# A decoder trunk on eight cores: planned slack for the loads of the memory rows and the gating weights

### What is the reference?

```python
for l in range(DEPTH):                                   # DEPTH = 2, S = 2048, D = 1024
    proj = rmsnorm(x, norm_mix_g[l]) @ w_in[l]
    y_a = pool_mixer(proj[a]) @ w_branch_a[l]
    y_b = forgetting_attention(q, k, v, logf) @ w_branch_b[l]       # 8 heads, causal
    y_c = spatial_gating(gelu(proj[c]), norm_g, sgu_w[l], sgu_b[l]) @ w_branch_c[l]
    x = x + merged(gates, y_a, y_b, y_c) @ w_out[l]
    kv = rmsnorm(mem, norm_mem_g[l]) @ w_xkv[l]                     # mem: 256 rows
    x = x + cross_attention(rmsnorm(x) @ w_xq[l], kv) @ w_xo[l]
    x = x + square(relu(rmsnorm(x) @ w_ff1[l])) @ w_ff2[l]
return rmsnorm(x, final_norm_g)

# in spatial_gating: w = sgu_w * causal; mixed = w @ rmsnorm(v) + b
```

### What does the change do?

A DMA operation gets a parameter `slack`, in nanoseconds, which the planner adds to the moment at which its model says the transfer has landed. The loads of the memory rows get 60000, those of the gating weights 15000, all others 0. Nothing else is changed: the same operations, buffers and waits, in an order of the engines that is planned anew.

```diff
@@ Prog.order
             if op.dma:
                 bus = max(bus, now + cost) + op.nbytes / 260.0
-                done = max(bus + 1500, now + cost + 4000)
+                done = max(bus + 1500, now + cost + 4000) + op.lat
             else:
                 done = now + cost + op.lat
@@ build
-        def dma(eng, out, in_, writes, reads, nbytes, group=None):
-            P.add(eng, [lambda h: h.dma_start(out=out, in_=in_)], writes, reads, 900 if eng == "pool" else 60, dma=True,
-                  group=group, nbytes=nbytes)
+        def dma(eng, out, in_, writes, reads, nbytes, group=None, slack=0):
+            P.add(eng, [lambda h: h.dma_start(out=out, in_=in_)], writes, reads, 900 if eng == "pool" else 60, lat=slack,
+                  dma=True, group=group, nbytes=nbytes)
@@ gating
-                        dma("sp", t_[:, 0:128].ap, sgu_wT[l, g], [t_[:, 0:128]], start_done, 65536)
+                        dma("sp", t_[:, 0:128].ap, sgu_wT[l, g], [t_[:, 0:128]], start_done, 65536, slack=15000)
@@ mem_load
-                    dma("sp", mT[:, dc, :].ap, memT[dc], [mT[:, dc, :]], [], 131072)
+                    dma("sp", mT[:, dc, :].ap, memT[dc], [mT[:, dc, :]], [], 131072, slack=60000)
```

### What does the profiler show before the change?

The page is one execution under the profiler, slowest core; times in us unless marked ns, Lnnn a source line. Parts: engine busy times, 40 slices in busy tenths (PEclk is TensorE's granted clock), DMA queues, the critical chain, the costliest instruction groups (busy, mean ns, idle before and its releaser), DMA issues.

```text
span 2363.5 us, 37788 instructions; the slowest of 8 cores (2347.9 to 2363.5 us)
## 1 busy us (share of the span) xinstructions
PE 2276.2 (96%) x13762; PEld 1145.1 (48%) x13984; DVE 1158.9 (49%) x1829; ACT 955.8 (40%) x1460; POOL 283.7 (12%) x284
## 2 busy tenths in 40 slices
PE   5899999999999999999999999999999999999997
PEld 2465654444444444444456656444444444444444
DVE  3456544444546534344573665444444564334345
ACT  5577663323534212111357867332354430302023
POOL 5201310001102000000120031000011110000000
PEclk8899999999999999999999999999999999999999
DMA  7321572224502433331322029333252134332003
GB/s 179 60 29 20 93 132 37 36 37 76 82 13 35 57 43 36 36 45 37 91 80 30 11 44 136 66 50 47 47 90 36 19 48 51 39 43 27 1 37 108
DMA packets 170293, 128.87 MB, mean 55 GB/s; under 512 B 6912, under 2 KB 143488, under 8 KB 170112
## 3 DMA queue, kind: packets, MB, share of 16 engines
q0 software_dynamic: 139680, 80.92, 26.6%
q1 hardware_dynamic: 30432, 45.51, 6.5%
HBM read 190.14 MB, written 16.78 MB: 88 GB/s over the span
## 4 chain that ended last, share of the span: by engine, by line
PE 88%; issue 2%; DVE 2%; DMA 2%; POOL 2%; ACT 2%; SPq 0%; DVEq 0%; ACTq 0%; POOLq 0%
PE ps L490 88%; ACT pb L441 1%; POOL A L447 1%; DMA wide<-w_xo 1%; DMA x<-xT 1%; POOL sB L447 1%; SPq L477 0%; DMA wsl<-w_xkv 0%; DVE hm L454 0%; DVE x L454 0%; DVE T L454 0%; DVE kT L466 0%; DMA wsq<-w_qkv 0%; DVE dT L454 0%; POOL kT L474 0%
## 5 line engine op out<-in xcount | busy, mean ns | idle before, releaser
L490 PE MATMUL ps<-A,wsl 128*128 128x512 bf16 x3502 | 788.5, 379 | 5.8 <-DVE T L454 0.9
L490 PEld LDWEIGHTS ps<-A,wsl 128*128 128x128 bf16 x3584 | 348.3, 98 | 416.2 <-issue 2.2
L441 ACT ACTIVATE T<-ps 128x512 f32<-128x512 f32 x224 | 133.6, 596 | 587.3 <-PE ps L490 585.4
L447 DVE TENSOR_TENSOR x<-ps,x 128x512 f32<-128x512 f32 (+2 forms) x336 | 220.5, 665 | 302.0 <-PE ps L490 302.0
L490 PE MATMUL ps<-hid,wsl 128*128 128x512 bf16 x1506 | 330.9, 379 | 1.6
L441 ACT ACTIVATE pb<-ps 128x1024 bf16<-128x1024 f32 (+1 forms) x320 | 275.3, 895 | 57.8 <-PE ps L490 56.4
L490 PEld LDWEIGHTS ps<-hid,wsl 128*128 128x128 bf16 x1536 | 150.3, 98 | 181.2
L454 DVE SCALAR_TENSOR_TENSOR T<-T,ps 128x512 f32<-128x512 f32 x160 | 107.1, 686 | 261.6 <-PE ps L490 207.2
L447 DVE TENSOR_TENSOR hid<-T 128x512 bf16<-128x512 f32 x192 | 133.0, 693 | 206.0 <-ACT T L441 206.0
L441 ACT ACTIVATE T<-ps,halfb 128x512 f32<-128x512 f32 x128 | 88.0, 687 | 241.0 <-PE ps L490 238.2
L454 DVE SCALAR_TENSOR_TENSOR A<-x,vecs,rstd 128x512 bf16<-128x512 f32 x186 | 133.6, 785 | 26.0 <-ACT rstd L441 26.0
(11 more groups left out here) (140 smaller groups left out, 2396.9 us busy)
## 6 DMA issues: line engine op xcount, KB each, us to landing
wsl<-w_ff POOLq DMA_DIRECT2D x52, 512.0 KB, 6.9
x<-xT SPq DMA_DIRECT2D x64, 256.0 KB
wsl<-w_in POOLq DMA_DIRECT2D x30, 512.0 KB, 7.7
wsl<-w_xkv POOLq DMA_DIRECT2D x16, 512.0 KB, 8.2
xsave<-x SPq DMA_DIRECT2D x32, 256.0 KB
x<-xsave SPq DMA_DIRECT2D x32, 256.0 KB
wsq<-w_qkv POOLq DMA_DIRECT2D x24, 256.0 KB, 5.8
w<-w_ff POOLq DMA_DIRECT2D x12, 512.0 KB, 7.4
```

The costliest lines, as they stand in the source:

```text
L441: P.add("act", [lambda h: h.activation(out=o, in_=i_, func=func, scale=sc, bias=bi)], [out], [in_] + more, 175 + 0.833 * size(out) + 90 * ...
L447: P.add(eng, [lambda h: h.tensor_tensor(out=o, in0=a, in1=b, op=op)], [out], [in0, in1], cost)
L490: fns.append(lambda h, o=o, l_=l_, r_=r_, start=start, stop=stop, kw=kw: h.matmul(o, lhsT=l_, rhs=r_, start=start, stop=stop, **kw))
```

### What were the times without the change?

| | |
|---|---|
| time, median of 3 | 2383.15 us (2382.79 to 2384.99) |
| profiled execution, its own time | 2365.17 us |
| its span, slowest core (core 2) | 2363.5 us |
| spans of all cores | 2347.9 to 2363.5 us |
| TensorE (PE) busy | 2276.2 us, 96% |
| VectorE (DVE) busy | 1158.9 us, 49% |
| ScalarE (ACT) busy | 955.8 us, 40% |
| GpSimd (POOL) busy | 283.7 us, 12% |
| chain of work that ended last | PE 88%, issue, DVE, DMA, POOL, ACT 2% each |

### Faster or slower?

The edit hardly moved the run time (-0.18%).

| | before | after |
|---|---|---|
| time, median of 20 | 2385.22 us | 2379.66 us |
| ratio after / before | | 0.9982 (95% interval 0.9974 to 0.9990) |
| span of the profiled execution, slowest core | 2363.5 us | 2377.0 us |

The change makes the kernel faster by 0.18%, about 4.3 us of 2383 (the interval is 2.4 to 6.2 us), half of the 8.5 us that were forecast. The two spans are not to be compared: in the executions behind the ratio, cores 0 to 3 ran the changed kernel at a lower granted clock from about 320 us on (0.93 to 0.94 between 560 and 620 us), and the profile of before is from an execution without that; stages behind 320 us are therefore read from cores 4 to 7.

What follows compares the result with a forecast made beforehand. TensorE was taken to set the end, standing behind ScalarE in the first attention stage: 6.9 + 4.4 = 11.3 us, capped near 9.5, less about 1; 2383.15 less 8.5 is 2374.6 us, range 2368 to 2384.

Steps and rivals of the forecast that it cites:

- what is waited for, and where the squares go: First attention stage, core 2: ScalarE's first square waits 5.39 us ahead of exponentials; squares move behind them, where memory has landed.
- The 1 us taken off: Deduction of about 1 us from the gain, for exponentials that now meet the squares elsewhere.
- Nothing for the gating weights: The 15 us slack on the gating weights' loads was put into the sum with no gain.
- the price of the wait at the end: First attention stage: up to 11.3 us go on core 2, but the step at the end is capped near 9.5 us.
- 6.9 us of standing: Core 2, 80 to 96 us: TensorE is busy for 9.09 of 16 us, so 6.9 us are lost standing.
- 4.4 us at the low clock: Core 2, 84 to 96 us: 8.89 us of work at clock 0.50 would take about 4.4 us less at full clock.
- the distance to core 4: Core 4 ends at 2354.0 us against 2363.5 and was taken to gain little, capping the step near 9.5 us.
- nothing in the second layer: The same orders are replanned in the second layer; nothing was put into the sum for it.
- The strongest counter-case: Replanning both layers makes two such waits where all cores meet them, removing one: about 2394 us; slower by over 0.2%, 0.09.

### Why the forecast had the mechanism right and the size at twice

**The main cause.** The change takes ScalarE's wait for the memory rows out of the first attention block, a fixed piece of TensorE's queue that begins at about 76 us. Before, a square of those rows stood ahead of the exponentials in ScalarE's fixed order, and TensorE stood with it. The block took 17.5 us on the mean of 32 cores (four executions with the old place of the squares) and takes 13.2 us on the mean of 32 cores with the new place; the last of eight cores leaves it at 97.4 us on the mean before and at 92.0 us after. That is 5.4 us, from four values a side that scatter over 95.9 to 100.0 and 90.6 to 93.7 us. Against it the memory slack's new plan makes a stretch of the second layer, from about 1240 to 1300 us, 1.1 us longer on every core: 60.9 to 61.1 us in 24 cores with that plan, 59.7 to 60.0 us in 40 without it. 5.4 - 1.1 = 4.3 us is also what the ratio of 0.9982 gives; that they meet so closely is luck, since the ratio's interval is 2.4 to 6.2 us and a part of the 5.4 us seems to be lost on the way (below). Moving three squares by hand, with every other queue as before, brought the block to 13.2 us without the loss in the second layer. Over many executions, the slowest of four cores of half a chip took 2358.4 us with it, 2358.5 with the change and 2361.3 before (standard errors 0.4, 0.6 and 0.2). The slack on the gating weights' loads alone left the time where it was (ratio 1.0002, interval 0.9992 to 1.0011).

**Right: what is waited for, and where the squares go.** They were forecast to find their data landed further down; they do, at 138.73 us on core 5, with no wait. The 1 us taken off for exponentials that meet them there doesn't show: the next stretch, from about 92 to 241 us, which holds the squares now, takes 148.5 us on the mean in both kernels. "Nothing for the gating weights" held too.

**Wrong: the price of the wait at the end, 9.5 us forecast, 5.4 us measured.** The forecast added 6.9 us of standing and 4.4 us at the low clock on the slowest core of one execution, and capped the 11.3 us at 9.5 us by the distance to core 4, of which it took that it gains little. Core 4 waited too: the block took 17.2 us there, 11.8 on the cores that didn't wait. Measured where the last core leaves the block, the gain is 5.4 us. Three things were off.

- On a core that waits in full, the wait costs 20.5 - 11.7 = 8.8 us, the longest blocks of that execution against an undisturbed one, not 11.3: the 6.9 us counted as standing hold short pauses that remain (1.9 us in three waits for exponentials on most cores after).
- The price was read from one execution, in which the full waits fell on cores that were late already (79.5 us at the entry of the block, 100.0 us at its end). The wait ends when a transfer lands, so a core that comes early can wait longest: in an execution of the old order (with a later load cut short, at about 303 us) a core that entered at 74.4 us, among the earliest, took 21.5 us. In three more executions with the old order the last core left at 95.9, 95.9 and 97.8 us. The end is set by the last core, not by the wait of one.
- With the wait gone the block isn't undisturbed. 13 of 32 cores reach 11.7 us; the others keep up to 16.8 us, by a second wait in the same queue (the logarithm of the forget gate, for a load of that gate's weights, 2.16 us on core 2 after) that the first had hidden, and by the low clock that comes with it, or even without it. With all waits on that load taken out of the changed kernel, the longest block fell from 16.3 to 14.4 us and the ratio was 0.9975 (0.9966 to 0.9984), an interval that overlaps that of the change. The slowest of four fell by 2.3 us (standard error 0.7), which points to a price at the end, but the two were timed apart, and a GpSimd operation was freed with the logarithm.

**Wrong: nothing in the second layer.** The forecast gave no reason for it, and the new plan costs 1.1 us there. The forecast had taken off about 1 us for exponentials that meet the squares, which is the same size by luck and another mechanism: 0.8 us of new waits on core 6 are for VectorE's copies of queries and keys.

**The strongest counter-case didn't come.** No second wait like the first one, in a place where all cores meet it, was made by the new plan.

**A theory that fell in the main.** That the rest of a gain of 7 to 9 us is given back at about 303 us, at the last load of the memory's key/value weights (a wait of 3.8 us on core 5 after), was not borne out: with that load cut to an eighth in both kernels, they stand 0.0014 apart, about 3.3 us. A smaller part seems to be lost there, since a core that comes earlier waits longer: with the load whole the last core is 6.0 us earlier than with the old place of the squares where that stretch begins, and 4.8 us where it ends (three executions a side); with the short load it is 3.5 us at both. Whether these 1.2 us are real is not settled.

**What stays open.** Which cores wait in full differs from execution to execution, and four executions on each side carry the means above. The changed kernel itself was profiled once. With the squares moved by hand the 1.1 us of the second layer should come back; the times don't show it (ratio 0.9985, interval 0.9969 to 1.0002; the slowest of four is 0.1 us below that of the change, with a standard error of 0.7).

The Trainium skill, "Trainium Architecture — The Big Picture", section "Inside one NeuronCore", says that each engine runs its own instruction stream and meets the others only through semaphores. The traces agree: exponentials whose scores were ready stood behind a square that waited for another transfer, 5.39 us on core 2.

### What carries over to other kernels?

Where a planner fixes queues from a model, look for an operation that stands at the head of a queue waiting for a transfer while ready work stands behind it; here, moving three such operations alone gave as much as the new plan, and a new plan should be searched for what it makes worse elsewhere. Price such a wait by when the last core leaves the stretch, over several executions, not by its length on the slowest core of one. Before taking a wait out, look for the next operation in the same queue that waits for a transfer, since the first may hide it, and for the next transfer that a core coming earlier will wait for.

### What did the runs show of the hardware?

TensorE's granted clock can fall without a long standstill. In the changed kernel with the waits on the forget gate's weights taken out, two cores with pauses of at most 0.9 us between 66 and 90 us went different ways: 0.52 and 0.63 of full speed, so mostly the lower of the two levels, from 80 to 88 us on one, 1.00 on the other, which did 81 matmuls in that time against 47. The Trainium skill, "TensorE: Matmul & The Clock Gate", Part 1, gives the lower level as the state of an idle array, and says of the slow matmuls at a kernel's start that their number is run-variable. These rows show the like from core to core in the middle of a kernel, but no standstill like the one before the change (TensorE busy for 0.20 us of 4 us, then a clock of 0.50) preceded the fall here.
